# Row norms by per-token sums in five columns, merged rows split inside the last gates, later barriers removed

### What is the reference?

```python
def _rmsnorm(x, w):
    y = x * lax.rsqrt(jnp.mean(x * x, axis=-1, keepdims=True) + RMS_EPS)
    return y * w
...
xn = _rmsnorm(x, lw["norm1_w"])
z, xbc, dt_raw, q, k, v, qm, gates = _split_cols(xn @ lw["w_in"], IN_SPLITS)
... # state-space mixer, block-sparse attention, attention to a memory
gs = jax.nn.sigmoid(gates.reshape(b, l, N_BRANCH, D_MODEL))
merged = (gs[:, :, 0] * (y_ssd @ lw["w_ssd_out"]) + gs[:, :, 1] * (y_att @ lw["w_attn_out"])
          + gs[:, :, 2] * (y_mem @ lw["w_mem_out"]))
h = x + merged @ lw["w_o"]
u = _rmsnorm(h, lw["norm2_w"]) @ lw["w_up"]
uc, ffn_new = _causal_dwconv(u, ffn_buf, lw["ffn_conv_w"], lw["ffn_conv_b"])
h = h + (jax.nn.silu(uc[..., :D_FF]) * uc[..., D_FF:]) @ lw["w_down"]
y = _rmsnorm(h, final_norm_w)
```

### What was edited?

- The norms add over features with one-column matmuls: tokens are the 128 rows of the result, five columns cover the 576 tokens. Mean, root and reciprocal work on [128, 5]; six small matmuls with the identity spread the result over [128, 576] in PSUM, where the scaling reads it.
- In the first norm the squares are shared (five rows on ACT, three on DVE) and TensorE adds them up. In the other two the last square isn't added by DVE but by TensorE.
- Low parts of rows 3, 5 and 6 of a norm are computed by POOL, with three buffers `t`.
- The constants and the second half of x are loaded on SP's queue; the constant tiles that DVE derives are computed ahead of the first norm.
- `merged` is split into high and low parts row by row inside the last gates, into tiles of its own; the product with `w_o` waits row by row. The load of x for the residual is issued there.
- The barriers after the first norm, after the last attention stage and after every later stage are removed, and the loops of these stages written out.

```diff
-                    pe.wait_ge(ready[0], ready[1] + k)
+                    pe.wait_ge(*ready[k])
...
+        SQ_ACT = 5
+        LO_POOL = (3, 5, 6)
...
+        def norm_stage(name, src, wname, hi, lo, plain=None, summed=None, meanwhile=None):
             st = ExitStack()
...
+            sq = None if summed else stage_sb(st, f"{name}_sq", [P, KT, T])
+            t = None if plain else stage_sb(st, f"{name}_t", [P, 3, T])
+            mean, rs = stage_sb(st, f"{name}_mean", [P, CH + 1]), stage_sb(st, f"{name}_rs", [P, CH + 1])
...
+            low = {}
+            for k in range(KT):
+                pooled = sum(j <= k for j in LO_POOL)
+                low[k] = (norm_lo_pool, at["lo_pool"] + pooled) if k in LO_POOL else (norm_lo, at["lo"] + k + 1 - pooled)
+            ready = [low[k] for k in range(KT)]
...
             def pe_f(pe):
-                pe.wait_ge(sq_used, done + kts)
-                for b, c0, cw in spans:
-                    mm = pe.matmul(psLE[:, b, 0:cw], ones, acc[:, c0:c0 + cw], start=True, stop=True)
+                if summed:
+                    acc, last = summed
+                    pe.wait_ge(sq_used, at["sq_used"] + KT - 1)
+                    pe.wait_ge(sq_ready, at["sq_ready"] + KT)
+                    for c, r in enumerate(rows):
+                        pe.matmul(psY[:, c:c + 1], acc[:, r], ones[:, 0:1], start=True, stop=False)
+                        mm = pe.matmul(psY[:, c:c + 1], last[:, r], ones[:, 0:1], start=False, stop=True)
+                else:
+                    for k in range(KT):
+                        if k < SQ_ACT:
+                            pe.wait_ge(sq_ready, at["sq_ready"] + k + 1)
+                        else:
+                            pe.wait_ge(sq_used, at["sq_used"] + k - SQ_ACT + 1)
+                        for c, r in enumerate(rows):
+                            mm = pe.matmul(psY[:, c * KT + k:c * KT + k + 1], sq[:, k, r], ones[:, 0:1], start=True, stop=True)
                 mm.then_inc(sum_full, 1)
+                pe.wait_ge(mean_ready, at["mean"] + 2)
+                for c, t0, t1 in ((0, 0, P), (1, P, 2 * P), (2, 2 * P, HALF), (2, HALF, 3 * P), (3, 3 * P, SEQ), (CH, SEQ, T)):
+                    first = t0 - rows[c].start
+                    mm = pe.matmul(psLE[:, t0 // HALF, t0 % HALF:t0 % HALF + t1 - t0], rs[:, c:c + 1].to_broadcast([P, P]),
+                                   ident[:, first:first + t1 - t0], start=True, stop=True)
+                mm.then_inc(sum_full, 1)
             def act_f(act):
...
+                if not summed:
+                    for k in range(SQ_ACT):
+                        act.wait_ge(x_in[k // (KT // 2)], 16)
+                        act.activation(sq[:, k, :], src[:, k, :], ACT.Square).then_inc(sq_ready, 1)
+                act.wait_ge(mean_ready, at["mean"] + 1)
+                act.activation(rs[:], mean[:], ACT.Sqrt).then_inc(root_ready, 1)
                 if hi is not None:
-                    for k in range(kts):
-                        act.wait_ge(t_ready, done + k + 1)
-                        act.activation(hi[:, k, 0:width], t[:, k % 2, :], ACT.Copy).then_inc(hi_ready, 1)
+                    for k in range(KT):
+                        act.wait_ge(t_ready, at["t"] + k + 1)
+                        act.activation(hi[:, k, :], t[:, k % 3, :], ACT.Copy).then_inc(hi_ready, 1)
+            def dve_low(dve, k):
+                dve.wait_ge(hi_ready, at["hi"] + k + 1)
+                dve.tensor_tensor(lo[:, k, :], t[:, k % 3, :], hi[:, k, :].bitcast(F32), ALU.subtract).then_inc(norm_lo, 1)
             def dve_f(dve):
                 link = chains["dve"]
...
+                if not summed:
+                    dve.wait_ge(x_in[1], 16)
+                    for k in range(SQ_ACT, KT):
+                        dve.tensor_tensor(sq[:, k, :], src[:, k, :], src[:, k, :], ALU.mult).then_inc(sq_used, 1)
+                dve.wait_ge(sum_full, at["sum"] + 1)
+                if not summed:
+                    link(dve.tensor_reduce(mean[:], psY[:, 0:(CH + 1) * KT].rearrange("p (c k) -> p c k", k=KT), AX, ALU.add))
+                dve.tensor_scalar(mean[:], psY[:, 0:CH + 1] if summed else mean[:], 1.0 / D, EPS, ALU.mult, ALU.add).then_inc(mean_ready, 1)
+                dve.wait_ge(root_ready, at["root"] + 1)
+                dve.reciprocal(rs[:], rs[:]).then_inc(mean_ready, 1)
                 if meanwhile:
                     meanwhile(dve)
...
+                dve.wait_ge(sum_full, at["sum"] + 2)
+                dst = plain if hi is None else t
+                for k in range(KT):
+                    if hi is not None and k >= 3:
+                        dve.wait_ge(*low[k - 3])
+                    dve.scalar_tensor_tensor(two(dst[:, k if hi is None else k % 3, :]), two(src[:, k, :]), f_(wname, k),
+                                             psLE[:, :, 0:HALF], ALU.mult, ALU.mult).then_inc(t_ready, 1)
+                    if hi is not None and k and k - 1 not in LO_POOL:
+                        dve_low(dve, k - 1)
+                if hi is not None:
+                    dve_low(dve, KT - 1)
+                    dve.wait_ge(norm_lo_pool, at["lo_pool"] + len(LO_POOL))
+                    dve.wait_ge(norm_lo, at["lo"] + KT - len(LO_POOL))
+            def pool_f(pool):
+                for k in LO_POOL:
+                    pool.wait_ge(hi_ready, at["hi"] + k + 1)
+                    pool.tensor_tensor(lo[:, k, :], t[:, k % 3, :], hi[:, k, :].bitcast(F32), ALU.subtract).then_inc(norm_lo_pool, 1)
+            return NormStage(pe_f, act_f, dve_f, pool_f, ready, at)
...
         def act_load(act):
...
+            act.dma_start(x_t[:, 0:KT // 2, :], io["x_t"][:, 0:KT // 2, :]).then_inc(x_in[0], 16)
             act.dma_start(fea[:], io["fea"]).then_inc(fea_in, 16)
+        def sp_load(sp):
+            sp.dma_start(cst[:], io["cst"][:, 0:CST_A]).then_inc(cst_in, 16)
+            sp.dma_start(x_t[:, KT // 2:KT, :], io["x_t"][:, KT // 2:KT, :]).then_inc(x_in[1], 16)
...
+        def dve_constants(dve):
...
+        def pe_merge(pe):
+            for m in range(KT):
+                pe_dense(pe, slot(n_merge, 2 * m), xn_hi, xn_lo)
+                if m == 0:
+                    pe.wait_ge(h_lo, KT)
+                    pe.wait_ge(h_olo, 4)
+                pe_dense(pe, slot(n_merge, 2 * m + 1), y_hi, y_lo)
+        def act_merge_high(act, m):
+            act.wait_ge(merged_done, before2 + m + 1)
+            act.activation(mg_hi[:, m, :], merged[:, m, :], ACT.Copy, scale=0.5).then_inc(mg_hi_ready, 1)
+        def act_merge(act):
+            act.wait_ge(memkv_out, 32)
+            for m in range(KT):
+                par, k0 = slot(n_merge, 2 * m)
+                act.wait_ge(dense_full[par], from_one(k0 + 1))
+                act.activation(two(gth[:, m % 2, :]), dps[:, par, :, 0:HALF], ACT.Tanh, scale=0.5).then_inc(dense_free[par], 1)
+                if m == 0:
+                    act.dma_start(h_res[:], io["x_t"]).then_inc(x_in[0], 16)
+                else:
+                    act_merge_high(act, m - 1)
+            act_merge_high(act, KT - 1)
+        def dve_merge_low(dve, m):
+            dve.wait_ge(mg_hi_ready, m + 1)
+            dve.scalar_tensor_tensor(mg_lo[:, m, :], merged[:, m, :], 0.5, mg_hi[:, m, :].bitcast(F32),
+                                     ALU.mult, ALU.subtract).then_inc(mg_lo_ready, 1)
+        def dve_merge(dve):
+            for m in range(KT):
+                gp, gk = slot(n_merge, 2 * m)
+                par, k0 = slot(n_merge, 2 * m + 1)
+                dve.wait_ge(dense_free[gp], gk + 1)
+                dve.wait_ge(dense_full[par], from_one(k0 + 1))
+                dve.scalar_tensor_tensor(two(tmp[:, m % 2, :]), two(gth[:, m % 2, :]), 1.0, dps[:, par, :, 0:HALF],
+                                         ALU.add, ALU.mult).then_inc(dense_free[par], 1)
+                dve.wait_ge(dense_free[par], k0 + 1)
+                dve.tensor_tensor(merged[:, m, :], merged[:, m, :], tmp[:, m % 2, :], ALU.add).then_inc(merged_done, 1)
+                if m:
+                    dve_merge_low(dve, m - 1)
+            dve_merge_low(dve, KT - 1)
...
+        def pe_wo(pe):
+            for m in range(KT):
+                pe_dense(pe, slot(n_wo, m), mg_hi, mg_lo, ready=counted(mg_lo_ready, 1) if m == 0 else None)
...
+        def dve_residual_sums(dve, n0, at):
+            for m in range(KT):
+                par, k0 = slot(n0, m)
+                dve.wait_ge(dense_full[par], from_one(k0 + 1))
+                dve.tensor_tensor(two(h_res[:, m, :]), two(h_res[:, m, :]), dps[:, par, :, 0:HALF], ALU.add).then_inc(dense_free[par], 1)
+                if m:
+                    dve.wait_ge(norm_sems[0], at["sq_ready"] + m)
+                    if m == 1:
+                        dve.tensor_copy(acc[:], sq2[:, 0, :]).then_inc(norm_sems[1], 1)
+                    else:
+                        dve.wait_ge(norm_sems[1], at["sq_used"] + m - 1)
```

(137 more changed lines are left out.)

63 lines of the change are left out of this document (14 added, 49 removed).

### What did one profiled run look like?

How to read it: one execution, slowest core, us unless ns; L and a number is a source line. 1 busy time by engine, 2 the same in 40 slices (tenths; PEclk the granted TensorE clock), 3 DMA queues, 4 the chain that set the end, 5 groups by cost and what they waited for, 6 DMA issues and landing times.

```text
span 1880.4 us, 35968 instructions
## 1 busy us (share of the span) xinstructions
PE 1754.6 (93%) x13854; PEld 1614.8 (86%) x13854; DVE 935.2 (50%) x1551; ACT 609.8 (32%) x1642; POOL 951.6 (51%) x1085
## 2 busy tenths in 40 slices
PE   3999999999999998998998989999797999999985
PEld 3889998899989998875777988779796999999985
DVE  6866677632774323664664622221226661562454
ACT  3445445523454201554443112310113330330221
POOL 3544434454443564221554433326464886886773
PEclk9999999999999999998999999999898999999998
DMA  3213222223223232113895355512321222222222
GB/s 145 68 57 105 93 82 70 103 68 115 82 68 104 99 101 82 35 46 101 274 311 203 104 197 188 207 46 78 117 78 45 79 82 88 79 83 87 79 79 93
DMA packets 53471, 198.37 MB, mean 105 GB/s; under 512 B 6354, under 2 KB 7379, under 8 KB 49619
## 3 DMA queue, kind: packets, MB, share of 16 engines
q1 hardware_dynamic: 41042, 131.62, 21.2%
q10 hardware_dynamic: 7488, 49.03, 7.3%
q0 software_dynamic: 4800, 15.73, 2.5%
HBM read 180.43 MB, written 15.92 MB: 104 GB/s over the span
## 4 chain that ended last, share of the span: by engine, by line
PE 83%; DVE 8%; DMA 3%; ACT 3%; issue 2%; POOL 1%; DVEq 0%; SPq 0%; ACTq 0%; POOLq 0%; PEldq 0%; PEld 0%
PE dps L220 64%; PE psLE L1554 1%; DMA pages<-kv_pages_dram 1%; DMA w_raw<-wstream_dram 1%; PE psY L1301 1%; PE psY L523 1%; PE psY L459 1%; PE psLE L509 1%; PE psY L476 1%; PE psY L1577 1%; PE psLE L2000 1%; PE psLE L1962 1%; PE psA L1291 1%; DVE cout L787 1%; DVE norm_t L305 1%
## 5 line engine op out<-in xcount | busy, mean ns | idle before, releaser
L2387 POOL TENSOR_TENSOR w_lo<-w_raw,w_hi 128x256 fp32r<-128x256 f32 x804 | 681.1, 877 | 16.8
L2383 POOL TENSOR_SCALAR w_hi<-w_raw 128x1024 fp32r<-128x1024 f32 x201 | 220.0, 1095 | 756.5 <-PE dps L220 740.9
L220 PE MATMUL dps<-xn_hi,w_hi 128*128 128x288 f32 x2320 | 518.2, 306 | 40.7 <-DVE xn_lo L309 19.8
L220 PE MATMUL dps<-xn_lo,w_hi 128*128 128x288 f32 x2320 | 504.6, 300 | 0.0
L220 PE MATMUL dps<-xn_hi,w_lo 128*128 128x288 f32 x2320 | 503.9, 299 | 0.0
L220 PEld LDWEIGHTS dps<-xn_hi,w_hi 128*128 128x128 f32 x2320 | 382.0, 193 | 73.4 <-issue 61.2
L220 PEld LDWEIGHTS dps<-xn_lo,w_hi 128*128 128x128 f32 x2320 | 382.4, 193 | 0.0
L220 PEld LDWEIGHTS dps<-xn_hi,w_lo 128*128 128x128 f32 x2320 | 381.1, 192 | 0.0
L220 PE MATMUL dps<-y_hi,w_hi 128*128 128x288 f32 x864 | 186.9, 298 | 5.9 <-POOL w_lo L2387 5.8
L220 PE MATMUL dps<-y_lo,w_hi 128*128 128x288 f32 x864 | 186.2, 297 | 0.0
L220 PE MATMUL dps<-y_hi,w_lo 128*128 128x288 f32 x864 | 186.0, 297 | 0.0
(11 more groups left out here) (356 smaller groups left out, 2418.9 us busy)
## 6 DMA issues: line engine op xcount, KB each, us to landing
w_raw<-wstream_dram SPq DMA_DIRECT2D x217, 512.0 KB, 3.4
pages<-kv_pages_dram SPq DMA_DIRECT2D x68, 256.0 KB, 3.9
pages<-kv_pages_dram POOLq DMA_DIRECT2D x60, 256.0 KB, 3.9
st_in<-state_t_dram ACTq DMA_DIRECT2D x8, 1024.0 KB, 5.0
ssm_s_dram<-st_in ACTq DMA_DIRECT2D x8, 1024.0 KB, 5.1
kc<-mem_kt_dram ACTq DMA_DIRECT2D x4, 2048.0 KB, 8.8
vc<-mem_v_dram ACTq DMA_DIRECT2D x3, 2048.0 KB, 7.9
x_t<-x_t_dram ACTq DMA_DIRECT2D x2, 1152.0 KB, 7.5
```

Of the source, the lines that this page charges most:

```text
L220: mm = pe.matmul(dps[:, par, b, 0:cw], w, a[:, k, c0:c0 + cw], start=(k == 0 and j == 0), stop=(k == nk - 1 and j == 2))
L2383: pool.tensor_scalar(w_hi[:, par, :], w_raw[:, par, :], 1.0, 1.0, ALU.mult, ALU.mult).then_inc(w_hi_done, 1)
L2387: ins = pool.tensor_tensor(w_lo[:, par, at], w_raw[:, par, at], w_hi[:, par, at].bitcast(F32), ALU.subtract)
```

### How fast was the old version?

| | |
|---|---|
| time, three runs | 1881.97, 1876.81, 1879.96 us; median 1879.96 us |
| profiled execution | 1882.17 us |
| its span on the core | 1880.4 us |
| mean granted TensorE clock | 0.971 of full speed |
| TensorE busy (matmul) | 1754.6 us, 93% of the span |
| VectorE busy | 935.2 us, 50% |
| ScalarE busy | 609.8 us, 32% |
| GpSimd busy | 951.6 us, 51% |
| chain that ended last | PE 83%, DVE 8%, DMA 3%, ACT 3% |

### What was predicted before the run?

TensorE was taken to set the time, with gains where it stands still around the norms and w_o: 12.5 + 4 + 3.5 + 7 + 2 = 29 us, so 1851 us, range 1843 to 1861 us.

### Did it help?

Run time went down by 1.1%.

| | before | after |
|---|---|---|
| time, median of four runs | 1878.38 us (1875.36 to 1881.97) | 1856.93 us (1852.31 to 1862.56) |
| ratio | | 0.9885, 95% interval 0.9856 to 0.9914 |
| span of the profiled execution | 1880.4 us | 1854.3 us |
| mean granted TensorE clock | 0.971 | 0.977 |
| TensorE busy | 1754.6 us, 93% | 1773.0 us, 96% |

The kernel became 21.5 us faster, with an interval of 16 to 27 us; the spans of the two profiled executions lie 26.1 us apart, and the profiled one of the kernel before (1882.17 us) was 3.8 us above its median. The prediction said 29 us less, 1851 us.

What follows compares the result with a forecast made beforehand.

Steps and rivals of the forecast that it cites:

- Merged rows: Between the last merge tile and the w_o product: 10.1 us wait goes, about 2.6 us of lower clock returns; 12.5 us taken.
- the barrier before the gates: Barrier ahead of the last gates, removed by the change: claimed to save 2 us.
- Second norm: Between w_o and continuous feed-forward work: reciprocal, 1.0 us addition, wide mean, root and barrier go, column and spreading matmuls come; net 4 us.
- Last norm: Norm after the feed-forward part: loses the same 3.76 us reciprocal, pays the same added matmuls; 3.5 us saved.
- First norm: Start of the program: 80 column records of 10 to 19 us, partly behind squares; reciprocal, low parts, barrier save about 7 us.
- the spreading: Matmuls spreading a norm's result: about 2 us against the gain after w_o; in the 1886 us case they eat the rest.
- The way to a slower kernel: Strongest case against, across the norms: late column sums, held-up first tiles and spreading matmuls give 1886 us; slower given 0.01.
- late column sums: In the 1886 us case, the 80 column records run at the low clock and end 10 us later than the old sum.
- held-up first tiles: In the 1886 us case, GpSimd's shared rows and the delayed weight stream hold both norms' first tiles up another 15 us.
- Constants moved ahead: Constants computed ahead of the initial norm: cost VectorE 5 us in the dt stage, TensorE hardly waited there; counted as nothing.

### Why was the prediction right in direction and range, and where it missed?

The prediction was 1851 us, 29 us less, with a range of 1843 to 1861; the kernel took 1856.93 us, 21.5 us less. The main cause of the gain is that TensorE no longer stops between the last gates and the product with w_o: with this part alone the kernel took 1863.36 us against 1880.88 us, 17.5 us of the 21.5. That the time lies in the range is in part luck: of the terms of the sum one was over 5 us too high and two together 2 to 3 us too low.

**Merged rows and the barrier before the gates: foreseen 12.5 + 2 us, found 15.7 us, 14.1 of it the change's.** From the last attention matmuls to the end of w_o the stretch fell from 170.2 to 154.5 us, in the changed kernel and in the one with this part alone. Foreseen was that a wait of 10.1 us goes, and 2.6 us of lower clock behind it. Both did. All 1152 records of gates and w_o ran without a stop in 153.69 us, of which the third that is w_o makes 51.2 us, against 53.84 us before. From 1350 to 1360 us the granted clock was 0.50 before and 1.00 after. The barrier brought 1.3 us and not 2: from the last attention matmul to the first gate it was 2.1 us before and 0.8 us after. The remaining 1.6 us are not the change's: the gates' 768 records took 104.2 us before, at a granted clock of 0.96 in their first 40 us, but 102.65 us with the old loop and the new norms, where the stretch was 168.6 us in all. Against that kernel the merged rows bring 14.1 us beside the 14.5 foreseen.

**Second norm: foreseen 4 us, found 5.4 to 6.2 us.** From the end of w_o to the second feed-forward tile it went from 26.1 to 20.7 and 19.9 us in two profiles. The reciprocal fell from 3.76 to 0.20 us, mean and root from 0.77 and 0.69 to 0.17 and 0.22 us, and a table load of 1.28 us, which I had not counted, left the chain. The addition of 1.0 us that was to go did not: TensorE still waited for an addition of 1.17 us; what went is the last square (0.69 us), which now runs beside it, and a barrier, so the sums began 1.9 us after w_o where they had begun 3.2 us after it. The 20 column records took 3.2 us in one profile, as the clock fell to half in the middle of them (records of 0.11, then 0.215 us), and 2.4 us in the other, where it held. In the other kernels with the new norm they took 2.8 to 4.4 us. The spreading matmuls took 2.8 us where about 2 were foreseen.

**Last norm: foreseen 3.5 us, found 4.0 to 4.6 us.** It went from 21.3 to 16.7 and 17.3 us. Here most or all of the column records ran at 0.11 us.

**First norm: foreseen 7 us, found 1.0 to 1.4 us. This is the step that failed.** I had put the 80 column records at 10 to 19 us "partly behind the squares" and let shorter reciprocal, low parts and barrier come on top as 7 us net. The records took 17.2 us, inside that span, but only 7.3 us of them lay behind the squares, and they ended at 25.1 us, where the old sum over partitions had ended at 22.8. What the reciprocal (3.75 to 0.19 us) and the smaller mean and root saved was eaten by these 2.3 us and by 2.8 us for the spreading, which I had not counted here, so scaling began 0.5 us later. Only the faster loop over the rows (10.9 us from the first scaling to the last low part, where it had been 12.4) and the missing barrier were left. With 36 wide matmuls (288 columns) ahead of the sums the first records took 0.117 us each, so the clock was the cost; but the granted clock fell to 0.50 again while the sums ran, also with four wide matmuls after every ten records, and the kernel gained nothing (1862.17 us). The Trainium skill, page "TensorE: Matmul & The Clock Gate", section "What's actually happening", has half rate as the idle state, released by activity. The trace agrees for dense work (pairs of 288-column matmuls of 0.68 us turn into pairs of 0.42 us within the first norm), while with the wide matmuls added the granted clock fell during one-column matmuls, with TensorE listed as busy for 4.00 of 4.00 us.

**The way to a slower kernel.** The prediction named late column sums (10 us), 15 us of held-up first tiles and the spreading as a way to 1886 us. The first part came true, at 2.3 us. The second did not: TensorE waited 6.8 us for the low parts of the weights, where it had waited 6.9, and GpSimd's rows cost the second norm 0.4 us and gained 0.7 us in the first. The total doesn't follow from its terms either: 25 us off a gain of 29 leave 1876 us, and for 1886 the spreading would have had to cost 10 us, where it took 2.8 us in each norm.

**Constants moved ahead: foreseen nothing, found 0.6 us.** TensorE had waited 0.6 us in the dt stage and now doesn't.

**Ahead of the last gates: whether the gain at the start is kept is not shown.** The stretches behind the attention stage add up to 25.2 us in both profiles of the changed kernel, but the times give 21; the profiled execution of the kernel before lay 3.8 us above its median, which is about that difference. The first 1238 us scatter more than the 2 us won at the start. Two kernels with the old first norm, whose programs are the same up to there, reached the last attention matmuls at 1238.4 and 1241.2 us; five with the new one (the changed kernel twice, with the barriers put back, with all low parts on VectorE, with the norms alone) at 1237.5, 1241.6, 1240.2, 1238.2 and 1233.7. (With wide matmuls added to the first norm, whose work starts 3.8 us later, it was 1244.0.) Part of the scatter goes with the granted clock: in slices of 10 us from 40 to 1240 us the missing clock adds up to 28.9 and 32.5 us in the first two, 27.2 and 30.7 us in the changed kernel, and 18.8 us in the kernel with the norms alone. One difference is steady: in the mixer TensorE now waits 14 times for VectorE's state update, 7.2 to 7.5 us, where it waited 7 times, 3.5 us, in every kernel with the new first norm and in none with the old one. That these 3.7 us take back the 2 us is not shown, since the kernel with the norms alone has them and came earliest.

### What carries over to other kernels?

Work that turns one stage's result into the next one's operands belongs into the loop that makes the rows: then only the last row's part is open, and the next product's first tile covers it, but only if no barrier stands between them (with the barriers put back TensorE waited 4.6 us there). A chain over [128, 576] that can be done on [128, 5] saves its reciprocal and root, yet pay attention to what carries it: each of the 80 one-column records in the first norm took 0.215 us, as long as its weight load (17.14 us of weight loads in 17.20 us), and where TensorE had been idle they ran at half clock from first to last. Price a new stretch of narrow matmuls at the lower clock. Dense work ahead of it helps only for a while: behind w_o the same 20 records took 2.4 us in one execution and 4.4 us in another. And read a small gain at the start of a long program in its own stretch: 2 us there can't be found again in a scatter of 8 us further on.

### What did the runs show that was not expected?

**Which of two engines starts first, by less than 0.1 us, goes with which of them is slowed, and with whether TensorE waits.** The same place in the mixer, before:

```profile
128.87 0.69 DVE L802 SCALAR_TENSOR_TENSOR feat<-cth,cout 128x512 f32<-128x512 f32 x1
128.89 1.56 POOL L2383 TENSOR_SCALAR w_hi<-w_raw 128x1024 fp32r<-128x1024 f32 x1 [6.36 <-PE dps L220]
...
130.56 0.69 DVE L854 TENSOR_TENSOR st_in<-st_in,psLE 128x512 f32<-128x512 f32 x1
```

and after:

```profile
126.55 1.04 POOL L2412 TENSOR_SCALAR w_hi<-w_raw 128x1024 fp32r<-128x1024 f32 x1 [6.29 <-PE dps L221]
126.61 1.53 DVE L831 SCALAR_TENSOR_TENSOR feat<-cth,cout 128x512 f32<-128x512 f32 x1
...
128.84 0.69 DVE L883 TENSOR_TENSOR st_in<-st_in,psLE 128x512 f32<-128x512 f32 x1
...
129.67 0.47 PE L476 MATMUL psLE<-cs_rhs,ones_top 128*128 128x512 f32 x1 [0.52 <-DVE st_in L883]
```

Before, VectorE started 0.02 us ahead of GpSimd and ran in 0.69 us while GpSimd took 1.56; after, GpSimd was 0.06 us ahead, kept its 1.04 us, and VectorE took 1.53. The state update (`st_in`) behind it then starts 2.2 us after this instruction's start in place of 1.7, and TensorE waits 0.52 us. With the barriers put back GpSimd was 0.02 us ahead at this place, and VectorE took 1.55 us. Over the mixer the 32 instructions of this VectorE group took 29.0 us in both kernels with the old first norm and 33.8 to 35.0 us in the six profiled executions with the new one, and GpSimd's 61 high parts went the other way, 71.5 to 67.9 us from before to after. The Trainium skill, page "SBUF — State Buffer", section "SBUF: two separate sides", says that the two engines share a port pair which whoever starts first holds for its whole instruction; for VectorE it names, among others, instructions with two inputs in SBUF against a GpSimd instruction that reads SBUF. Both pairs of rows agree: the VectorE instruction reads `cth` and `cout`. What in the new first norm moves the two engines against each other was not tried.

**The listed clock can be 1.00 where the durations are those of half.** In the first 40 us of the changed kernel the profile lists a clock of 1.00, while one-column records take 0.215 us as they do at a listed 0.50 in the second norm. With wide matmuls added ahead, the listed clock is 0.50 from 16 us on, in the same sums, with the same durations. Early in a span the durations have to be read, not the clock.
